# Causal masks of two attentions: minima on DVE after the exponential in place of mask matmuls before it

## What was changed

The mask matmuls of both attentions are gone, and scores leave TensorE unmasked. DVE instead takes the minimum of the exponentials with a table that holds 0 where a key is masked and 3e38 elsewhere. In the stick-breaking attention that is one minimum for each masked slot and key block, in place on `EZ` (f32), and both the logarithm on ScalarE and the product with `EC` on DVE wait for it. In the latent attention it is one minimum for each masked step, in place on `Pm` (bf16), over both key blocks and 130 columns, and the product with the values waits for it. The latent table has six entries, not five. Both tables share one load semaphore, and the loads of `wu` count on the semaphores of `wcq`.

```diff
@@ -22,7 +22,7 @@
 DFF = 5632
 NCT = 44
 EPS = 1e-6
-NEG = -30000.0
+CAP = 3.0e38
 BLOCKS = ([0, 3, 4, 7, 8, 11, 12, 15], [1, 2, 5, 6, 9, 10, 13, 14])
 NKB = [4, 8, 12, 16]
 
@@ -31,9 +31,8 @@
 SC_SB = 128 ** -0.5
 SC_ML = 192 ** -0.5
 NMS = 5
-NMM = 5
+NMM = 6
 MSB_COLS = [(0, 2), (0, 130), (0, 132), (130, 260), (130, 260)]
-MML_COLS = [(0, 66), (0, 130), (130, 196), (130, 260), (0, 66)]
 
 
 class Arena:
@@ -88,7 +87,7 @@
     off = kb - 4 * s
     if off < 0:
         return None
-    return 4 if s == 0 and off == 0 else off
+    return 4 + off if s == 0 and off < 2 else off
 
 
 def c_lo(s, kb):
@@ -215,7 +214,7 @@
     s_posf, s_posb, s_ds, s_halo = sem("pos_as_float"), sem("pos_over_partitions"), sem("table_dve"), sem("own_halo")
     s_xa = [sem(f"xa_loaded{i}") for i in range(NXA)]
     s_wkr, s_wckv, s_wk, s_wv, s_wq, s_wcq = (sem("wkr_loaded"), sem("wckv_loaded"), sem("wk_loaded"),
-                                              sem("wv_loaded"), sem("wq_loaded"), [sem(f"wcq_loaded{j}") for j in range(4)])
+                                              sem("wv_loaded"), sem("wq_loaded"), [sem(f"wcq_then_wu_loaded{j}") for j in range(4)])
     s_sq, s_one, s_ln, s_rs, s_nrm = (sem("x_squared"), sem("x_summed"), sem("x_ln"), sem("x_rsqrt"), sem("x_normed"))
     s_ck, s_cks, s_ckl, s_ckll, s_ckr, s_ckn = (sem("ckv_matmul"), sem("ckv_squared"), sem("ckv_summed"), sem("ckv_ln"),
                                                 sem("ckv_rsqrt"), sem("ckv_normed"))
@@ -247,7 +246,7 @@
     msk = AR.alloc("msk", [128, NMS, CHP], BF16)
     AR.release("wkr", "wckv")
     cqnT = AR.alloc("cqnT", [128, 4, 4, CHP], BF16)
-    s_msk = sem("msb_loaded")
+    s_msk = sem("masks_loaded")
 
     def a_sp():
         def load(p):
@@ -716,12 +715,16 @@
         return place
 
     place = unit_sched()
-    s_mml, s_wo = sem("mml_loaded"), sem("wo_loaded")
+    s_wo = sem("wo_loaded")
     s_wm = [sem(f"wm_loaded{i}") for i in range(2)]
     s_wuv, s_wuv1 = sem("wuv_loaded"), sem("wuv1_loaded")
     s_pj, s_pje = sem("proj_matmul"), sem("proj_evac")
     s_z, s_ez, s_spl, s_c, s_cp = sem("z_matmul"), sem("exp_z"), sem("softplus"), sem("cum_matmul"), sem("cum_completed")
     s_ec, s_am, s_f = sem("exp_cum"), sem("weights"), sem("av_matmul")
+    s_ezm = sem("exp_z_masked")
+    ncap = [0]
+    for t in range(NT):
+        ncap.append(ncap[-1] + sum(msb_idx(s, kb) is not None for s, kb in pair_of(t)))
     s_oc = [sem(f"osb_copied{c}") for c in range(2)]
     s_oe = [sem(f"osb_scaled{c}") for c in range(2)]
     s_oq = [sem(f"osb_squared{c}") for c in range(2)]
@@ -756,7 +759,7 @@
 
     def c_sp():
         sp.wait_ge(s_pj, unit_no[(6, "Q", 3)] + 1)
-        sp.dma_start(out=mskm[:], in_=mml_d.ap()).then_inc(s_mml, 16)
+        sp.dma_start(out=mskm[:], in_=mml_d.ap()).then_inc(s_msk, 16)
 
     def unit_mm(u, i):
         h, kind, n = units[u]
@@ -834,11 +837,8 @@
             if t >= 1:
                 pe.wait_ge(s_ez, t)
             for c, (s, kb) in enumerate(pair_of(t)):
-                mi, lo = msb_idx(s, kb), c_lo(s, kb)
-                r = mm(PS(c, lo, CH), kT[h % 2][:, kb * 128:(kb + 1) * 128], qT[h % 2][:, s, lo:CH], start=True, stop=(mi is None))
-                if mi is not None:
-                    m0, m1 = MSB_COLS[mi]
-                    r = mm(PS(c, m0, m1), cbf[:, IDB, :], msk[:, mi, m0:m1], start=False, stop=True)
+                lo = c_lo(s, kb)
+                r = mm(PS(c, lo, CH), kT[h % 2][:, kb * 128:(kb + 1) * 128], qT[h % 2][:, s, lo:CH], start=True, stop=True)
             r.then_inc(s_z, 1)
 
         def complete(t):
@@ -872,7 +872,6 @@
                        start=first, stop=(kb == 0), skip_group_check=True)
             r.then_inc(s_f, 1)
 
-        pe.wait_ge(s_msk, 16)
         pe.wait_ge(s_f0e, len(F0))
         pe.wait_ge(s_cqn, 16)
         for t in range(NT + 2):
@@ -917,6 +916,7 @@
                 act.activation(EC[:, :, lo:CH], psA[:, 2:4, lo:CH], AF.Exp).then_inc(s_ec, 1)
             if t < NT:
                 act.wait_ge(s_ez, t + 1)
+                act.wait_ge(s_ezm, ncap[t + 1])
                 if t >= 2:
                     act.wait_ge(s_cp, ncp[t - 1])
                     act.wait_ge(s_c, t - 1)
@@ -929,8 +929,16 @@
                 if i == unit_len(units[u][1]) - 1:
                     unit_evac(u)
 
+        dve.wait_ge(s_msk, 16)
         for t in range(NT + 3):
             if t < NT:
+                if ncap[t + 1] > ncap[t]:
+                    dve.wait_ge(s_ez, t + 1)
+                for c, (s, kb) in enumerate(pair_of(t)):
+                    mi = msb_idx(s, kb)
+                    if mi is not None:
+                        m0, m1 = MSB_COLS[mi]
+                        dve.tensor_tensor(EZ[t % 3][:, c, m0:m1], EZ[t % 3][:, c, m0:m1], msk[:, mi, m0:m1], ALU.min).then_inc(s_ezm, 1)
                 finished(2 * t)
             e = t - 3
             if e >= 0:
@@ -949,6 +957,7 @@
             i = t - 1
             if 0 <= i < NT:
                 dve.wait_ge(s_ec, i + 1)
+                dve.wait_ge(s_ezm, ncap[i + 1])
                 if i >= 2:
                     dve.wait_ge(s_f, i - 1)
                 lo = both_lo(i)
@@ -1006,6 +1015,11 @@
     s_s, s_p, s_pv = sem("score_matmul"), sem("exp_scores"), sem("pv_matmul")
     s_rl, s_rd, s_om, s_omg, s_omq = sem("den_ln"), sem("den_recip"), sem("oml_normed"), sem("oml_scaled"), sem("oml_squared")
     s_oraw = sem("oml_copied")
+    s_pm = sem("scores_masked")
+    nmasked = [0]
+    for t in range(NT):
+        s, j = mhead[t % 20]
+        nmasked.append(nmasked[-1] + (mml_idx(s, 2 * j) is not None))
     s_omh = sem("oml_halo_packed")
 
     def c_pool():
@@ -1071,7 +1085,6 @@
             dve.tensor_tensor(ssq[:, g, 8:9], PS(b, 16, 17), ssq[:, g, 8:9], ALU.add).then_inc(s_mue, 1)
 
     def c_pe():
-        pe.wait_ge(s_mml, 16)
         pe.wait_ge(s_pje, len(units))
         pe.wait_ge(s_ez, NT)
         pe.wait_ge(s_ec, NT)
@@ -1087,6 +1100,8 @@
         def weigh(q):
             h, s, j, c = mslot(q)
             pe.wait_ge(s_p, q + 1)
+            if nmasked[q + 1] > nmasked[q]:
+                pe.wait_ge(s_pm, nmasked[q + 1])
             if j == 0 and c >= 1:
                 pe.wait_ge(s_oraw, c)
             for e in range(2):
@@ -1113,12 +1128,9 @@
                 for e in range(2):
                     kb = 2 * j + e
                     b = 2 * (t % 2) + e
-                    mi, lo = mml_idx(s, kb), c_lo(s, kb)
+                    lo = c_lo(s, kb)
                     mm(PS(b, lo, CH), kn[i][:, kb * 128:(kb + 1) * 128], qn[i][:, s, lo:CH], start=True, stop=False)
-                    r = mm(PS(b, lo, CH), krT[:, kb * 128:(kb + 1) * 128], qr[i][:, s, lo:CH], start=False, stop=(mi is None))
-                    if mi is not None:
-                        m0, m1 = MML_COLS[mi]
-                        r = mm(PS(b, m0, m1), cbf[:, IDB, :], mskm[:, mi, m0:m1], start=False, stop=True)
+                    r = mm(PS(b, lo, CH), krT[:, kb * 128:(kb + 1) * 128], qr[i][:, s, lo:CH], start=False, stop=True)
                 r.then_inc(s_s, 1)
             q = t - 2
             opens = q >= 0 and mslot(q)[2] == 0
@@ -1166,7 +1178,15 @@
                 act.activation(sqm[:, s, :], om[c % 2][:], AF.Square).then_inc(s_omq, 1)
 
     def c_dve():
+        dve.wait_ge(s_msk, 32)
         for t in range(NT + 5):
+            q = t - 1
+            if 0 <= q < NT and nmasked[q + 1] > nmasked[q]:
+                h, s, j, c = mslot(q)
+                mi, lo = mml_idx(s, 2 * j), c_lo(s, 2 * j)
+                dve.wait_ge(s_p, q + 1)
+                dve.tensor_tensor(Pm[q % 3][:, :, lo:lo + HC], Pm[q % 3][:, :, lo:lo + HC], mskm[:, mi:mi + 2, lo:lo + HC],
+                                  ALU.min).then_inc(s_pm, 1)
             q = t - 2
             if 0 <= q < NT and last_of(q):
                 h, s, j, c = mslot(q)
@@ -1217,7 +1237,7 @@
     s_gb2 = sem("norm_rows_loaded")
     s_xr = [sem(f"xr_loaded{i}") for i in range(2)]
     s_x1 = [sem(f"x1_stored{i}") for i in range(2)]
-    s_wu = [sem(f"wu_loaded{i}") for i in range(3)]
+    s_wu, wu_base = s_wcq[0:3], 16
     s_oh = sem("o_halo_packed")
     s_rso, s_rsl = sem("o_rsqrt"), sem("o_ln")
     s_om2, s_tp, s_y = sem("o_matmul"), sem("o_sb_scaled"), sem("o_summed")
@@ -1316,7 +1336,7 @@
                 r = mm(PS(n, 0, CH), wu[0][hh][:, k, :], h2T[:, k, sl, 0:CH], start=(k == 0), stop=(k == 15))
             r.then_inc(s_um, 1)
 
-        pe.wait_ge(s_wu[0], 32)
+        pe.wait_ge(s_wu[0], wu_base + 32)
         pe.wait_ge(s_h2z, 1)
         up(0, 0)
         turn(7, [0, 1])
@@ -1504,7 +1524,7 @@
     def e_pe():
         for ct in range(1, NCT):
             i = ct % 3
-            pe.wait_ge(s_wu[i], 32 * (ct // 3 + 1))
+            pe.wait_ge(s_wu[i], wu_base + 32 * (ct // 3 + 1))
             for hh in range(2):
                 pe.wait_ge(s_t0, 2 * (ct - 1) + hh + 1)
                 for s in range(4):
@@ -1749,10 +1769,10 @@
```

(4 more changed lines are left out.)

## The program it belongs to

```python
# stick-breaking attention, 8 heads x 128; strictly causal
z = jnp.einsum('bqhd,bkhd->bhqk', q[:, q0:q_end], k[:, :q_end]).astype(jnp.float32) * scale
mask = s[None, :] < t[:, None]
log_1m = jnp.where(mask, -jax.nn.softplus(z), 0.0)
after = lax.cumsum(log_1m, axis=3, reverse=True) - log_1m
a = jnp.where(mask, jnp.exp(jax.nn.log_sigmoid(z) + after), 0.0)
...
# latent attention, 8 heads x (128 + 64 rotary); causal by chunks of 64
scores = (s_nope.astype(jnp.float32) + s_rope.astype(jnp.float32)) * scale
mask = s_chunk[None, :] <= t_chunk[:, None]
p = jax.nn.softmax(jnp.where(mask, scores, -jnp.inf), axis=-1)
```

## Baseline

| | |
|---|---|
| time, median of 3 runs | 1866.88 us (1865.94 to 1973.78) |
| the profiled execution's own time | 1859.02 us |
| its span, slowest core (all: 1853.9 to 1858.0) | 1858.0 us |
| PE busy | 1786.1 us (96%), 13760 matmuls |
| DVE busy | 806.9 us (43%), 1136 instructions |
| ACT busy | 727.9 us (39%), 1241 instructions |
| chain that ended last | PE 85%, DVE 5%, ACT 4%, issue 4% |
| mask matmuls, stick-breaking (`L841`) | 152, from 185.9 to 585.4 us, 164 to 221 ns recorded |
| mask matmuls, latent (`L1121`) | 128, from 600.3 to 774.1 us, 192 to 220 ns recorded |

### Profiler output for the unedited kernel

The page is one execution under the profiler, slowest core; times in us unless marked ns, Lnnn a source line. Parts: engine busy times, 40 slices in busy tenths (PEclk is TensorE's granted clock), DMA queues, the critical chain, the costliest instruction groups (busy, mean ns, idle before and its releaser), DMA issues.

```text
span 1858.0 us, 36997 instructions; the slowest of 8 cores (1853.9 to 1858.0 us)
## 1 busy us (share of the span) xinstructions
PE 1786.1 (96%) x13760; PEld 1288.1 (69%) x13760; DVE 806.9 (43%) x1136; ACT 727.9 (39%) x1241; POOL 108.7 (6%) x208
## 2 busy tenths in 40 slices
PE   6899999999988999899899999999999999999998
PEld 2558777777755888644488888888888885444443
DVE  6863344444446554366544444444444442101033
ACT  3532666666686666656522222222222221101021
POOL 0000000000000000000000000000000001000010
PEclk9999999999999999999999999999999999999999
DMA  9732212121122830154533343344334456644466
GB/s 232 207 65 35 35 24 36 23 35 25 24 34 43 130 49 9 43 159 144 136 69 69 74 87 69 69 80 81 69 70 85 75 92 127 123 80 79 80 156 196
DMA packets 41932, 154.08 MB, mean 83 GB/s; under 512 B 4736, under 2 KB 6160, under 8 KB 39312
## 3 DMA queue, kind: packets, MB, share of 16 engines
q0 software_dynamic: 29920, 105.40, 32.6%
q1 hardware_dynamic: 11840, 46.31, 7.5%
HBM read 231.91 MB, written 16.78 MB: 134 GB/s over the span
## 4 chain that ended last, share of the span: by engine, by line
PE 85%; DVE 5%; ACT 4%; issue 4%; DMA 1%; DVEq 0%; ACTq 0%; POOL 0%; SPq 0%; POOLq 0%
PE psB L1512 16%; PE psA L1512 16%; PE psA L1660 6%; PE psB L1660 6%; PE psB L780 5%; PE psB L785 4%; PE psB L782 2%; PE psB L1671 2%; PE psA L1671 2%; PE psB L1095 2%; PE psA L1117 2%; PE psB L1102 2%; PE psA L1118 2%; PE psA L341 2%; PE psA L838 2%
## 5 line engine op out<-in xcount | busy, mean ns | idle before, releaser
L1512 PE MATMUL psA<-h2T,wu 128*128 128x260 bf16 x2752 | 312.0, 274 | 0.0
L1512 PE MATMUL psB<-h2T,wu 128*128 128x260 bf16 x2752 | 312.0, 274 | 0.0
L1512 PEld LDWEIGHTS psA<-h2T,wu 128*128 128x128 bf16 x2752 | 268.8, 98 | 36.2
L1512 PEld LDWEIGHTS psB<-h2T,wu 128*128 128x128 bf16 x2752 | 268.8, 98 | 36.2
L955 DVE TENSOR_TENSOR Am<-EZ,EC 128x520 bf16<-128x520 f32 (+1 forms) x160 | 107.8, 674 | 197.6 <-ACT EC L917 196.8
L1523 ACT ACTIVATE A<-psB,gp_s 128x1040 f32<-128x1040 f32 x44 | 53.6, 1217 | 255.7 <-PE psB L1512 252.4
L1542 DVE SCALAR_TENSOR_TENSOR A<-psB,gp_s,A 128x1032 f32<-128x1032 f32 x44 | 56.9, 1293 | 187.2 <-ACT A L1523 187.2
L1523 ACT ACTIVATE A<-psA,gp_s 128x1040 f32<-128x1040 f32 x44 | 53.6, 1217 | 214.5 <-PE psA L1512 210.7
L917 ACT ACTIVATE EC<-psA 128x520 f32<-128x520 f32 (+1 forms) x160 | 92.9, 580 | 88.2 <-PE psA L860 87.4
L1660 PE MATMUL psA<-wdp,G 128*128 128x512 bf16 x528 | 119.2, 379 | 0.0
L1660 PE MATMUL psB<-wdp,G 128*128 128x512 bf16 x528 | 119.2, 379 | 0.0
(11 more groups left out here) (249 smaller groups left out, 2720.5 us busy)
## 6 DMA issues: line engine op xcount, KB each, us to landing
wu<-wup_p POOLq DMA_DIRECT2D x88, 512.0 KB, 8.2
wdp<-wdn_p POOLq DMA_DIRECT2D x44, 512.0 KB, 5.3
xa<-x_p SPq DMA_DIRECT2D x32, 512.0 KB, 10.2
wo<-w_o POOLq DMA_DIRECT2D x4, 2048.0 KB, 18.6
xr<-x_own SPq DMA_DIRECT2D x8, 1024.0 KB, 7.1
x1s<-yv SPq DMA_DIRECT2D x8, 1024.0 KB, 4.7
out<-y SPq DMA_DIRECT2D x16, 384.0 KB, 4.1
wk<-wk_p POOLq DMA_DIRECT2D x8, 512.0 KB, 5.8
```

What stands on the lines that cost most here:

```text
L1512: r = mm(PS(4 * hh + s, 0, CH), wu[i][hh][:, k, :], h2T[:, k, s, 0:CH], start=(k == 0), stop=(k == 15))
```

## Forecast, written ahead of the run

The prediction took TensorE to bound the kernel where the change acts. 13.5 us of removed matmuls less 2.5 us given back made 11 us saved, hence 1855.5 us, range 1848 to 1864.

## Measured

New time over old: 1.006, so slower.

| | before | changed |
|---|---|---|
| median, the same series of runs | 1867.19 us | 1876.99 us |
| ratio | | 1.006, 95% interval 1.0047 to 1.0073 |
| profiled execution | 1859.02 us | 1893.38 us, cores 1872.3 to 1892.3 |

The change makes the kernel about 10 us slower.

What follows compares the result with a forecast made beforehand.

Steps and rivals of the forecast that it cites:

- the price of the minima: On DVE: 152 f32 minima cost some 43 us in the first attention, 64 bf16 up to 20 us in the second; DVE has room.
- 1.05 us of slack: Between the exponential's end and the same step's logarithm: 1.05 us, said to cover two minima of 0.56 us.
- for later evacuations: 2.5 us given back for less slack in the last stick-breaking head, with little projection work, and for later evacuations.
- a way to the other side: DVE takes minima in program order, delaying 104 masked steps of the first attention 0.2 us each: 21 us added, about 1874 us.
- 13.5 us of removed matmuls: On TensorE, both attentions: 280 mask matmuls at 0.055 us make about 15 us, taken as 13.5 us for narrow masks.
- The minima's duration: On DVE: 0.28 us for a minimum of 130 columns, estimated from operations of 520 and 260 f32 columns.
- DVE's load: DVE was busy 42.71 and 54.56 of 100 us in the two attentions, so it had room for the minima.

## Review

### Why the prediction was wrong

The prediction was 1855.5 us, 11 us faster; measured was about 10 us slower, by a ratio of 1.006.

**The main cause.** The minima wait for the exponential of the current step, and behind them in DVE's queue stands the copy that empties a finished output accumulator, for which TensorE's next product with the values waits. That happens at three steps of nearly every head and makes them 0.94, 0.46 and 0.57 us longer than before. With nothing moved but the copy, ahead of the minima, the first attention went from 420.0 to 405.6 us, TensorE's wait for the copy from 11.0 to 0.5 us, and the ratio to the kernel before from 1.006 to 0.998 (1858.65 us against 1862.22 in that series of runs). The Trainium skill, page "PSUM — Partial Sum Buffer", section "Engine vs sequencer instructions", says that the queues of ScalarE, VectorE and GpSimdE are strict first-in, first-out. The trace agrees: in the changed kernel such a copy started only at 354.63 us, behind minima that started at 354.21, and with the copy put first it started 0.26 us into the exponential, ahead of them.

**Where the reasoning failed.** The step was the price of the minima. The prediction looked at the chain that they are in, from the exponential to the logarithm, and found 1.05 us of slack. That part was right nearly everywhere: ScalarE waited noticeably for a minimum only once in the first attention on core 6, 0.7 us. Only at the last step of a head was the slack too small; there the step stays 0.23 us longer even with the copies moved, and is 0.06 us longer without minima. The prediction then gave 2.5 us back for the last head "and for later evacuations". That one term stood for all the work queued behind the minima, and it was mis-sized: the placement alone cost about 14 us in the first seven heads, 369.4 us against 355.5 with the copy moved. The prediction also named a way to the other side: the minima stand between evacuations in the order of DVE's program, which delays every one of the 104 masked steps by 0.2 us, to 1874 us in all. The order was the right thing to look at. But the loss sits in three steps a head and is two to five times as large there, and the sum still set the full 13.5 us of removed matmuls against it, so that 1874 is close to the measured 1877 is in part luck. The stated range, up to 1864 us, left this case out. The diff shows that the minimum was put first in the step, and the kernel shows which copy follows and who waits for it; the trace before showed the copy beginning 0.08 us into the exponential. To set these side by side was missed.

**The gain from the matmuls.** It was priced at 13.5 us, 0.05 us for each of the 280, and this term was too large as well. Two kernels that differ only in whether the first attention has its mask matmuls, both without minima there, took 357.3 and 352.8 us for its first seven heads: 4.5 us, or 0.034 us for each of their 133 mask matmuls, 21 of which were only 2 columns wide. The last head gained nothing. (Against the kernel before, the same heads are 6.5 us shorter, but 2.0 of these stay when the mask matmuls are put back: one product a head started late in the kernel before.) With the minima in the second attention alone, 2.4 us were gained there on a core that kept its clock and nothing on one that did not; the ratio was 0.9989, with 1.0 inside its interval. The best case run, without any mask in the first attention, was 0.9969, or some 6 us. So about half of the 13.5 us reached the end.

**The clock.** The prediction did not ask what TensorE's clock would do. These windows are the first 10 us of the last stick-breaking head on core 6, before and with the copies moved ahead of the minima. The columns are the busy time (and instructions) of TensorE, its weight loads, DVE, ScalarE and GpSimd, then the granted clock, the DMA share and GB/s:

```profile
545.00:555.00 10.00, 6.66 (x61) 4.05 (x61) 4.40 (x12) 8.13 (x18) 1.15 (x3) 1.00 0.79 111
```

```profile
547.00:557.00 10.00, 7.98 (x49) 3.99 (x49) 6.30 (x22) 7.78 (x17) 0.95 (x3) 0.57 0.83 121
```

With a granted clock of 0.57 most of this window ran at 1.2 GHz. On all eight cores of each of the four profiled kernels that have no mask matmuls in the first attention (the changed one and three experiments) the clock was at 1.2 GHz for 6.8 to 13.7 us near the start of this head; on none before; with the mask matmuls back, on three of eight, for at most 6.8 us. That the thinner work of TensorE brings the fall is an inference from this pattern, from one profile of each kernel, and not shown by an experiment. Nor does the clock explain most of what this head lost. It takes 50.5 us in the changed kernel and 50.2 with the copies moved, against 47.3 before; but without the minima, where the clock fell on all eight cores too, it takes only 47.9 to 48.5. With the mask matmuls back and no minima it takes 47.4 to 47.6 us on the five cores whose clock stayed, and 48.0, 48.0 and 48.9 on the three whose clock fell. So the fall goes with some 0.4 to 1.4 us, and about 2 us go with the minima, also when the copies come first.

**The minima's duration** was right: 0.28 us estimated, 0.292 measured. The Trainium skill, page "VectorE: DVE Perf Modes", section "The TRN2 errata — SBUF-src ops pay a fixed extra latency per instruction", gives (N+151)/0.96 ns for an f32 addition of two tensors, checked there at N of 512 and 2048. An estimate by that rule is 293 ns for 130 columns; the trace agrees, for a minimum of an f32 tensor with a bf16 one. DVE's load was no obstacle either: it was busy for 49.4 us of the 100 from 400 to 500 us.

### What to carry to other kernels

An instruction that moves to an idle engine brings its wait with it. Price not only the chain that it joins but everything that stands behind it in that engine's queue: for each such instruction, ask whether it was ready before the new wait ends, and who waits for it. Put work that is ready, above all a copy that frees an accumulator, ahead of work that has to wait; here this order was worth 0.8% of the kernel, more than the removed matmuls brought (0.3%). The distance between two starts, 0.06 us here, was too high a price for a removed matmul: 0.034 us each came out in the first attention. And where matmuls are taken from TensorE in thinly filled stretches, read the granted clock of the new profile before counting them as time.

### What the runs showed of the hardware

- An operation on DVE behind another can start before the first one's recorded end, and by how much depends on both. On core 6 of the changed kernel a minimum of 130 columns is recorded as 294 ns, and a second minimum behind it starts 0.21 us after its start; one of 2 columns is recorded as 160 ns, and the next starts 0.08 us after it. The copy that empties an accumulator starts about 0.24 us after the minimum in front of it, at 132 columns (388.12 to 388.37 us) as at 2 (392.04 to 392.28 us on core 7 of the kernel whose minima were cut to 2 columns), so there a narrower minimum freed nothing.
- Each further semaphore wait on the product of `EZ` and `EC` put its start about 0.07 us later, though the semaphore had long been at its value. In the kernel before, the product starts 0.10 us after the end of the exponential in the first two steps, where it has one wait, and 0.17 in nearly all others, where it has two. In the changed kernel, with one wait more, it is 0.17 and 0.24; without the minima of the first attention and their wait it is 0.10 and 0.17 again. It did not reach the end: the unmasked steps six to ten kept their length, taken together, in the first five heads.
- In the kernel before, one product in each of the heads two to seven starts 0.52 to 0.54 us after the exponential and not 0.17, at the same steps on all eight cores, and a step soon after it is 0.33 to 0.35 us longer. With these mask matmuls kept and only the second attention changed, this was gone. Its cause is not known, but 2 us between two kernels came from it here without any change to the work of this stretch.
